# First block accumulated in eight banks, slices 2 to 7 loaded in pairs, the norm vector on ScalarE's queue, w_out low parts later

### What is the reference?

```
u = rms_norm(x, norm_mix_g)                       # (2048, 1024)
q, k, v, b, c, h = split(u @ w_in)                # 6 x 512 wide
attn = diff_attention(q, k, v)                    # 4 heads, every query sees all 2048 keys
conv = b * conv3_centred(c * h)
x = x + concat(rms_norm(attn), conv) @ w_out
x = x + swiglu(rms_norm(x))
out = rms_norm(x)
```

### What does the change do?

Four things. (1) SyncE loads slices 0 and 1 one by one and slices 2 to 7 of x, w_k and w_v in pairs; ScalarE's own queue loads the norm vector; the first x and the first w_k get separate semaphores. (2) In slices 0 to 3 TensorE computes all four key tiles and all four value tiles (24 matmuls a slice, eight banks). Behind them come the last four slices by tile: value tile 0, value tile 1, the statistics, key tiles 0 to 3 with the spread of the norm and bias chunks between them, value tiles 2 and 3. Value tiles 0 and 1 now lie in the banks of the statistics and the spread, so ScalarE copies them out first (two new copies of 128x512), and their split reads the copy. (3) ScalarE's order behind the first block's splits changes accordingly. (4) At the end of attention three of VectorE's w_out low parts and the last reciprocal change places.

```diff
-            for kt in range(KT):
+            for kt in range(2):
                 sp.dma_start(x_raw[0][:, kt], x_blocks[0, :, kt]).then_inc(first_loaded[kt], 16)
-                sp.dma_start(wk_raw[:, kt], w_k[:, kt]).then_inc(first_loaded[kt], 16)
-                if kt == 0:
-                    sp.dma_start(gain[:, :], norm_mix_g).then_inc(gain_loaded, 16)
+                sp.dma_start(wk_raw[:, kt], w_k[:, kt]).then_inc(first_loaded[kt] if kt else first_wk_loaded, 16)
                 sp.dma_start(wv_raw[:, kt], w_v[:, kt]).then_inc(w_rows_loaded[kt], 16)
+            for i in range(1, PAIRS):
+                two = slice(2 * i, 2 * i + 2)
+                sp.dma_start(x_raw[0][:, two], x_blocks[0, :, two]).then_inc(first_loaded[2 * i], 16)
+                sp.dma_start(wk_raw[:, two], w_k[:, two]).then_inc(first_loaded[2 * i], 16)
+                sp.dma_start(wv_raw[:, two], w_v[:, two]).then_inc(w_rows_loaded[2 * i], 16)
...
+            nc.scalar.dma_start(gain[:, :], norm_mix_g).then_inc(gain_loaded, 16)
...
             for kt in range(KT):
-                act.wait_ge(first_loaded[kt], 32)
+                act.wait_ge(first_loaded[kt if kt < 2 else kt // 2 * 2], 32 if kt else 16)
...
+            def move_v(n):
+                act.wait_ge(v_done, n + 1)
+                nc.scalar.activation(v_unscaled[:, n], value_bank(n), ACT.Copy).then_inc(v_moved, 1)
+
+            move_v(0)
+            move_v(1)
             split_x(1, 0)
-            keep_row(0)
             v_hi(0, 0)
             v_hi(0, 1)
+            keep_row(0)
             split_k(0)
             keep_bias(0)
+            split_x(1, 1)
             keep_bias(1)
-            split_x(1, 1)
...
-                    if g == 1 and 0 < u < UNITS - 1:
+                    if g == 1 and 0 < u < UNITS - 2:
                         recip(u + 1)
...
-                    elif u + 2 == UNITS and g < GROUPS - 1:
-                        split_w_out(g + 1)
+                    elif u + 2 == UNITS and g == 0:
+                        split_w_out(1)
+                        recip(UNITS - 1)
+                    elif u + 2 == UNITS and g == GROUPS - 1:
+                        split_w_out(2)
+                    elif u + 1 == UNITS and g == 0:
+                        split_w_out(3)
...
-            for kt in range(KT):
-                if kt < KT - 1:
-                    keys_kt(0, kt)
-                if kt == KT - 2:
-                    stats_of(0)
-                if kt == KT - 1:
-                    spread_of(0)
-                    pe.wait_ge(x_lo_ready, KT)
+            for kt in range(SLICED):
+                keys_kt(0, kt)
                 pe.wait_ge(wv_lo_ready, kt + 1)
-                for tt in range(2):
+                for tt in range(4):
                     values_kt(0, tt, kt)
-            keys_kt(0, KT - 1)
+
+            def rest_of_values(tt):
+                for kt in range(SLICED, KT):
+                    pe.wait_ge(x_lo_ready, kt + 1)
+                    pe.wait_ge(wv_lo_ready, kt + 1)
+                    values_kt(0, tt, kt)
+
+            def rest_of_keys(h):
+                for kt in range(SLICED, KT):
+                    keys_kt(0, kt, (h,))
+
+            rest_of_values(0)
+            rest_of_values(1)
+            pe.wait_ge(v_moved, 1)
+            stats_of(0)
+            rest_of_keys(0)
+            pe.wait_ge(v_moved, 2)
+            spread_of(0)
+            rest_of_keys(1)
             bias_chunk(0)
+            rest_of_keys(2)
             bias_chunk(1)
-            values_of(0, 2)
+            rest_of_keys(3)
             bias_chunk(2)
-            values_of(0, 3)
+            rest_of_values(2)
             bias_chunk(3)
+            rest_of_values(3)
             bias_chunk(4)
```

More of the change, by code:

```diff
@@ L42 @@
 V_FIRST = KEY_TILES // 2
+SLICED = 4
 W_OUT_SPLITS = {2: (0,), 3: (1,), 4: (2,), 5: (3,)}
@@ L145, in build @@
         k_part = [at(STAGE + 4 * K + 8 * K * n, f"k_{'hi' if n == 0 else 'lo'}", [P, HEADS, BANK], F32R) for n in range(2)]
+        v_unscaled = at(STAGE + 28 * K, "v_unscaled", [P, 2, ATT])
         v_part = [at(STAGE + 20 * K + 8 * K * n, f"v_{'hi' if n == 0 else 'lo'}", [P, BLOCKS, ATT], F32R) for n in range(2)]
@@ L221, in build, with value_bank @@
         y_banks = (6, 7, 2, 3)
+        def value_bank(n):
+            return banks[:, 6 + n] if n < 2 else v_bank[n % 2]
         def tile_bank(n):
@@ L234, in build @@
         w_rows_loaded = sems("w_v_w_out_and_w_down_loaded", DOWN_SLOTS)
+        first_wk_loaded = sem("first_wk_loaded")
         first_squared, first_added = sem("first_squared"), sem("first_added")
@@ L242, in build @@
         v_done, v_hi_ready, v_lo_ready = map(sem, ("v_done", "v_hi_ready", "v_lo_ready"))
-        v_pair_stored, V_BEFORE = first_loaded[4:6], 32
+        v_moved = sem("first_values_moved_out_of_their_bank")
+        v_pair_stored, V_BEFORE = (first_loaded[4], first_loaded[6]), 32
         xo_loaded, wo_loaded = sem("xo_loaded"), sems("wo_loaded", OWN_LOADS)
@@ L252, in build @@
         window_loaded = sems("window_loaded", 3)
-        k_loaded, K_BEFORE = [first_loaded[2 * i:2 * i + 2] for i in range(2)], 32
+        k_loaded, K_BEFORE = [(first_loaded[0], first_loaded[1]), (first_loaded[2], first_loaded[3])], 32
         q_doubled, q_kept = sem("q_doubled"), sem("q_kept")
@@ L576, in _ @@
             for kt in range(KT):
-                act.wait_ge(first_loaded[kt], 32)
+                act.wait_ge(first_loaded[kt if kt < 2 else kt // 2 * 2], 32 if kt else 16)
                 nc.scalar.activation(x_part[0][0][:, kt], x_raw[0][:, kt], ACT.Copy, scale=gain[:, kt:kt + 1]).then_inc(x_hi_ready, 1)
+                if kt == 0:
+                    act.wait_ge(first_wk_loaded, 16)
                 nc.scalar.activation(wk[0][:, kt], wk_raw[:, kt], ACT.Copy).then_inc(wk_hi_ready, 1)
@@ L583, in _ @@
                 nc.scalar.activation(into, x_raw[0][:, kt], ACT.Square).then_inc(first_squared, 1)
-                act.wait_ge(w_rows_loaded[kt], 16)
+                act.wait_ge(w_rows_loaded[kt if kt < 2 else kt // 2 * 2], 16)
                 nc.scalar.activation(wv[0][:, kt], wv_raw[:, kt], ACT.Copy).then_inc(wv_hi_ready, 1)
@@ L615, in v_hi @@
                 act.wait_ge(v_done, n + 1)
-                nc.scalar.activation(v_part[0][:, tt], v_bank[n % 2], ACT.Copy, scale=rstd_col[:, n:n + 1]).then_inc(v_hi_ready, 1)
+                source = v_bank[n % 2]
+                if n < 2:
+                    act.wait_ge(v_moved, n + 1)
+                    source = v_unscaled[:, n]
+                nc.scalar.activation(v_part[0][:, tt], source, ACT.Copy, scale=rstd_col[:, n:n + 1]).then_inc(v_hi_ready, 1)
+            def move_v(n):
[3 more added lines that the diff above has]
+            move_v(1)
             split_x(1, 0)
-            keep_row(0)
             v_hi(0, 0)
             v_hi(0, 1)
+            keep_row(0)
             split_k(0)
             keep_bias(0)
+            split_x(1, 1)
             keep_bias(1)
-            split_x(1, 1)
             v_hi(0, 2)
@@ L629, in _ @@
             split_x(1, 2)
+            keep_bias(3)
             v_hi(0, 3)
-            keep_bias(3)
             keep_bias(4)
@@ L721, in split_w_out @@
             def split_w_out(kt):
-                act.wait_ge(w_rows_loaded[kt], 32)
+                act.wait_ge(w_rows_loaded[kt], 32 if kt < 2 or kt % 2 == 0 else 16)
                 nc.scalar.activation(wp[kt][0][:, :], wp_raw[kt][:, :], ACT.Copy).then_inc(wp_hi_ready, 1)
@@ L825, in split_down @@
             def split_down(f):
-                act.wait_ge(w_rows_loaded[f % DOWN_SLOTS], 16 * (f // DOWN_SLOTS + 1 + 2 * (f % DOWN_SLOTS < KT)))
+                act.wait_ge(w_rows_loaded[f % DOWN_SLOTS], 16 * (f // DOWN_SLOTS + 1 + (f % DOWN_SLOTS < KT) + (f % DOWN_SLOTS in (0, 1, 2, 4, 6))))
                 nc.scalar.activation(wd[f % DOWN_SLOTS][0][:, :], wd_raw[f % DOWN_SLOTS][:, :], ACT.Copy).then_inc(wd_hi_ready, 1)
@@ L944, in v_lo @@
                 dve.wait_ge(v_hi_ready, n + 1)
-                nc.vector.scalar_tensor_tensor(v_part[1][:, tt], v_bank[n % 2], rstd_col[:, n:n + 1],
+                source = v_unscaled[:, n] if n < 2 else v_bank[n % 2]
+                nc.vector.scalar_tensor_tensor(v_part[1][:, tt], source, rstd_col[:, n:n + 1],
                                                v_part[0][:, tt].bitcast(FP32), ALU.mult, ALU.subtract).then_inc(v_lo_ready, 1)
@@ L1226, in _, with keys_kt @@
         def _(pe):
-            def keys_kt(b, kt):
+            def keys_kt(b, kt, heads=range(HEADS)):
                 pe.wait_ge(x_lo_ready, KT * b + kt + 1)
@@ L1230, in keys_kt @@
                     pe.wait_ge(wk_lo_ready, kt + 1)
-                for h in range(HEADS):
+                for h in heads:
                     if kt == 0 and b:
@@ L1244, in values_kt @@
                 for i, (x, w) in enumerate(PASSES):
-                    last = nc.tensor.matmul(v_bank[n % 2], x_part[b % 2][x][:, kt, tt * P:(tt + 1) * P], wv[w][:, kt],
```

(6 more changed lines are left out.)

### What did one profiled run look like?

One profiled execution on the slowest core, in us unless ns is written; L12 is line 12 of the kernel. 1 busy time (PEld: TensorE's weight loads), 2 busy tenths in 40 slices (PEclk: granted clock), 3 DMA queues, 4 the chain that ended last, 5 costly groups with the idle time before them and its releaser, 6 DMA issues.

```text
span 540.7 us, 6830 instructions; the slowest of 8 cores (536.1 to 540.7 us)
## 1 busy us (share of the span) xinstructions
PE 525.5 (97%) x2677; PEld 440.8 (82%) x2677; DVE 300.8 (56%) x403; ACT 256.7 (47%) x374; POOL 147.5 (27%) x112
## 2 busy tenths in 40 slices
PE   8799999999999999999999989999999999999995
PEld 7687788888888889999788878788888888888883
DVE  1966805754315354468979956726645545378231
ACT  4765504453113455555687828446344354276121
POOL 0521600527100221558789881220000000000000
PEclk9899999999999999999999999999999999999998
DMA  7990851380619859897978498149445554386111
GB/s 166 251 254 19 235 222 37 118 309 3 156 27 284 318 161 328 237 292 239 316 239 233 122 280 299 76 165 319 176 162 196 221 199 156 155 300 180 65 39 39
DMA packets 42391, 102.67 MB, mean 190 GB/s; under 512 B 4020, under 2 KB 20404, under 8 KB 37684
## 3 DMA queue, kind: packets, MB, share of 16 engines
q1 hardware_dynamic: 42072, 101.72, 58.7%
q10 hardware_dynamic: 288, 0.52, 0.3%
HBM read 84.37 MB, written 17.86 MB: 189 GB/s over the span
## 4 chain that ended last, share of the span: by engine, by line
PE 85%; DVE 4%; issue 4%; ACT 2%; DMA 2%; POOL 2%; SPq 0%; POOLq 0%; DVEq 0%
PE banks L1556 22%; PE banks L1245 16%; PE banks L1237 16%; PE banks L1581 8%; PE banks L1358 8%; PE banks L1384 4%; PE banks L1409 3%; PE banks L1434 2%; DMA wk_raw<-in_w_k 2%; PE banks L1395 2%; DVE exp L1021 1%; PE banks L1565 1%; DVE a_t_lo L1034 1%; ACT exp L680 1%; DVE w_out_lo L1083 1%
## 5 line engine op out<-in xcount | busy, mean ns | idle before, releaser
L1556 PE MATMUL banks<-gate_up_hi,z_t_hi 128*128 128x512 f32 x176 | 70.6, 401 | 0.0
L1556 PE MATMUL banks<-gate_up_hi,z_t_lo 128*128 128x512 f32 x176 | 69.0, 392 | 0.0
L1556 PE MATMUL banks<-gate_up_lo,z_t_hi 128*128 128x512 f32 x176 | 68.8, 391 | 0.0
L1134 DVE TENSOR_TENSOR gate_up_lo<-gate_up_raw,gate_up_hi 128x2048 fp32r<-128x2048 f32 x21 | 48.1, 2291 | 31.1 <-ACT gate_up_hi L781 31.1
L863 DVE SCALAR_TENSOR_TENSOR x_lo<-x_raw,gain,x_hi 128x512 fp32r<-128x512 f32 x32 | 41.7, 1333 | 21.2 <-ACT sq L551 16.0
L1237 PE MATMUL banks<-x_hi,wk_hi 128*128 128x512 f32 x124 | 49.6, 400 | 3.0 <-DVE wk_lo L877 3.0
L534 POOL TENSOR_TENSOR row_rstd<-row_mean,neg_half 128x1 f32<-128x1 f32 x4 | 2.2, 549 | 180.3 <-DVE row_mean L1218 178.1
L1245 PE MATMUL banks<-wv_hi,x_hi 128*128 128x512 f32 x128 | 51.2, 400 | 0.0
L1237 PE MATMUL banks<-x_lo,wk_hi 128*128 128x512 f32 x128 | 50.8, 397 | 0.2 <-DVE x_lo L863 0.2
L1237 PE MATMUL banks<-x_hi,wk_lo 128*128 128x512 f32 x128 | 50.9, 398 | 0.0
L1245 PE MATMUL banks<-wv_lo,x_hi 128*128 128x512 f32 x128 | 50.2, 392 | 0.0
(11 more groups left out here) (166 smaller groups left out, 1210.8 us busy)
## 6 DMA issues: line engine op xcount, KB each, us to landing
gate_up_raw<-in_w_gate_up SPq DMA_DIRECT2D x22, 1024.0 KB, 7.6
w_down_raw<-in_w_down SPq DMA_DIRECT2D x22, 512.0 KB, 5.4
w_own_raw<-in_w_own SPq DMA_DIRECT2D x16, 512.0 KB, 6.8
k_stacked<-k_stacked SPq DMA_DIRECT2D x8, 1024.0 KB, 11.9
x_raw<-in_x_blocks SPq DMA_DIRECT2D x12, 512.0 KB, 7.9
window<-bias_vectors SPq DMA_DIRECT2D x4, 1088.0 KB, 9.6
k_stacked<-k_hi SPq DMA_DIRECT2D x8, 512.0 KB, 5.3
k_stacked<-k_lo SPq DMA_DIRECT2D x8, 512.0 KB, 7.0
```

What stands on the lines that cost most here:

```text
L1134: nc.vector.tensor_tensor(gu[c % 3][1][:, four], gu_raw[c % 3][:, four], gu[c % 3][0][:, four].bitcast(FP32), ALU.subtract).then_inc(gu_lo ...
L1556: last = nc.tensor.matmul(banks[:, idx % 4], z_t[z][:, kt, t * P:(t + 1) * P], gu[c % 3][w][:, kt], start=(kt == 0 and i == 0), stop=(kt = ...
```

### What were the times without the change?

| what | value |
|---|---|
| median of 3 runs | 544.42 us (542.9 to 544.61) |
| the profiled execution: its time, and the span of its slowest core | 542.5 us, 540.7 us |
| PE busy | 525.5 us (97%) |
| DVE busy | 300.8 us (56%) |
| ACT busy | 256.7 us (47%) |
| POOL busy | 147.5 us (27%) |
| DMA moved | 102.67 MB, mean 190 GB/s |

### Did it help?

Run time went up by 1.0%.

The changed kernel takes 549.29 us (median of 4 runs, 547.34 to 550.85) against 544.07 us for the kernel before in the same comparison: a ratio of 1.0102, 95% interval 1.0077 to 1.0127. It is slower by about 5.5 us, clear of the noise and outside the range that was forecast. In some executions of either kernel the cores of one die show a lower granted clock; the ratios leave these out, and of a profile that caught one only the other die's cores are read.

What follows compares the result with a forecast made beforehand. The prediction took TensorE, busy 97% of the span, to bound the kernel nearly everywhere. Its terms, 1.8 - 0.5 + 0.9 = 2.2 us off 544.4, gave 542.2 us, range 539.9 to 544.6 us.

Steps and rivals of the forecast that it cites:

- what is left over behind the eight-tile slices runs without a wait: First block, after slices 0 to 3: TensorE's remaining work has no wait; two new ScalarE copies lie beside 2.7 us of matmuls each.
- A new wait of 0.5 us for slice 7: First block: value tile 0 asks for slice 7 at about 35 us, so TensorE likely waits about 0.5 us.
- worst case: First block: paired loads late, slice 7 ready near 40 us, 5 us wait plus slow clock, 547 us; chance of slower 0.1.
- 1.8 us off the wait for slice 1: First block: 1.4 us of value matmuls inside TensorE's 2.96 us wait, and slice 1 about 0.4 us sooner.
- the slow stretch behind this wait: First block, after the slice 1 wait: about eight matmuls 0.43 us apart, about 1.6 us lost, expected to remain.
- 0.9 us at the end of attention: End of attention: TensorE's 1.63 us wait for GpSimd's second pass shrinks, reciprocal about 0.5 us sooner; 0.9 us gained.
- the feared wait of the third projection for its own low part: End of attention: third projection waits for its later low part; no separate size, allowed for in the 0.9 us gain.

### Why was the prediction wrong?

The prediction was 542.2 us, 2.2 us faster; the kernel takes 549.29 us against 544.07 us for the kernel before, a ratio of 1.0102 (1.0077 to 1.0127; all ratios below are to the kernel before as well).

The main cause is the new order of TensorE's work in the first block, at two places: it reaches bias chunk 2 before that chunk's bank is free, and it calls for slices 6 and 7 before they are split. With the loads and the end of attention as changed, moving bias chunks 2 and 3 one value tile later brought the ratio to 1.0035 (1.002 to 1.0051), and doing all eight tiles in five slices instead of four as well brought it to 0.9941 (0.9919 to 0.9963). The paired loads are not the main cause: added to the kernel before, alone, they gave 1.0002 (0.9986 to 1.0017).

- **That what is left over behind the eight-tile slices runs without a wait.** This is the step that failed. The copies out of the value banks were priced, but not who frees the bank that bias chunk 2 (one matmul, into the bank of bias chunk 0) needs: ScalarE's copy of chunk 0 stands behind its split of key tile 3, and TensorE now reaches chunk 2 directly behind key tile 3. The term was put at nothing; every core waited 1.92 us there, and on three of the eight (windows from 52 to 66 us at a clock of 0.88, the other five at 1.00) TensorE ran slowly behind it. Taking this wait away was worth 3.6 us.
- **A new wait of 0.5 us for slice 7, against a call at about 35 us.** The mechanism was right and the size was not. The prediction's own figures, a last low part ready at 37.6 us and a call at 35 us, give 2.6 us; it took most of that off because larger loads should bring the slice sooner. They did not: the last low part begins at 34.1 us on average before and at 35.3 us after (36.9 and 39.7 us on the slowest core), and TensorE's call for slices 6 and 7, which came at 37.5 us for slice 7 on the slowest core, fell on top of them: none to 4.4 us of waiting a core, 1.7 us on average. A slow stretch came with it on the slowest core: eight matmuls 0.43 us apart instead of 0.23 us. That is what the prediction had kept for its worst case, with a chance of 0.1 for slower, outside its range and added up too low: 5 us of waiting and 1.6 us of slow clock against 2.7 us won lose 3.9 us and give 548.3, not 547 us. One more eight-tile slice removed these waits and took 5 us off, of which 2.7 us are seen in the traces as an earlier start of the second block. The time is that of the slowest of eight cores, so the bad tail of a wait counts and not its average; the prediction used one core's row as if it were typical.
- **1.8 us off the wait for slice 1.** The direction was right, the size too large. On the slowest core 2.96 us became 0.34 and 1.49 us, 1.1 us less; over the cores the average fell from 2.2 to 1.3 us. Slice 1 did not come 0.4 us sooner: its w_k low part was ready at 14.7 us on average before and at 15.3 us after. And the slow stretch behind this wait, which the prediction left in, went on the slowest core.
- **0.9 us at the end of attention.** Right in its mechanism and too small: with that part alone in the kernel before the ratio was 0.9954 (0.993 to 0.9978), 2.5 us. GpSimd's two operations, 2.27 and 3.20 us beside VectorE's low parts, took 1.20 and 2.45 us without them, TensorE's wait of 1.63 us for them went whole, and the feared wait of the third projection for its own low part did not come. The page "SBUF — State Buffer" of the Trainium skill, section "Who interferes with whom", says that a VectorE instruction with two SBUF inputs contends with a GpSimd instruction that reads SBUF; a low part of w_out is such an instruction, and by that rule taking it away speeds GpSimd. The trace agrees, with 5.47 us falling to 3.65 us.

The sum: the end of attention gives 0.46%, and the ratio of the whole change to that part, 1.0102 to 0.9954, leaves about 1.5% or 8 us that the new first block costs. The two repairs together (bias chunks later, five slices) took 1.0102 to 0.9941, 8.8 us, about what the new first block costs. With both the kernel stands at 0.9941, and the end of attention alone at 0.9954, with overlapping intervals: a first block free of the new waits is level with the old one, and no gain of its own is shown.

Three things stay open. Within the new order, single loads gave 1.0063 (1.0034 to 1.0091) and holding back the next block's loads gave 1.0063 (1.003 to 1.0097); both intervals overlap that of the changed kernel and in both the waits for the last slices stayed, so a share of about 0.4% for the loads is neither shown nor ruled out. The norm vector's move to ScalarE's queue was in every variant with the new order and never alone. And of the 8.75 us by which the slowest core's first block ends later, a later first matmul (0.5 us), more waiting (5.2 us) and slow stretches (3.0 us for 1.6 us) make up about 7.1 us; the rest was not taken apart. A part is edges: 12 key matmuls behind a bias chunk take 2.99 us, in the middle of a run 2.72 us.

### What carries over to other kernels?

When work is reordered so that a burst touches all remaining slices in turn, compare the burst's call time with the ready time of the last slice on every core, and give it slack of several microseconds: here slice 7 was ready 3.6 to 9.5 us ahead of its call in the old order and up to 3.0 us behind it in the new one, though it came only about 1.2 us later on average. For every reused bank, follow the instruction that frees it through its engine's own order, since the wait can hang on the tile just computed. And price a wait with what the clock does behind it: on the slowest core here a wait of 3.04 us was followed by eight matmuls 0.43 us apart instead of 0.23 us, another 1.6 us.

### What was not expected of the hardware?

- TensorE's clock fell behind some short waits and not behind others of the same length. After the 1.92 us wait ahead of bias chunk 2, three cores ran at half the clock for seven or eight matmuls (0.43 us apart) and five went on at full clock (0.23 us). The slow ones had waited for slices before; so had some that stayed at full clock. Nor does the length decide: one core waited 2.96 us for slice 7 and stayed at full clock, another 3.04 us and did not. What decides stays open here.
- Loads of 512 KB instead of 256 KB moved the first block no faster. Between 17 and 34 us the changed kernel's core 4 drew 259 GB/s at a DMA share of 1.00 and the kernel before 227 GB/s at 0.95, but the next block's x was in flight as well, and the last w_v transfer landed at 35.0 instead of 33.8 us. With the pairs alone the ratio was 1.0002.
- VectorE's low part of w_k (128x512) took 1.75 to 1.78 us where GpSimd's add of squares was running when it began, and 0.68 or 0.69 us otherwise, also where the add began during it (slice 2 on core 4 before: low part at 19.52 us, add at 19.94 us). That holds in the first five slices on all eight cores of both kernels.
